# Group norm inside the attention and an output projection that begins with the heads' transposes

**Trace summary.** The page is one execution under the profiler, slowest core; times in us unless marked ns, Lnnn a source line. Parts: engine busy times, 40 slices in busy tenths (PEclk is TensorE's granted clock), DMA queues, the critical chain, the costliest instruction groups (busy, mean ns, idle before and its releaser), DMA issues. The chain is left out here.

```text
span 2439.5 us, 34223 instructions
## 1 busy us (share of the span) xinstructions
PE 2290.7 (94%) x14016; PEld 1486.1 (61%) x14016; DVE 956.1 (39%) x1774; ACT 640.8 (26%) x1031; POOL 114.0 (5%) x133
## 2 busy tenths in 40 slices
PE   6999999999999999999999998999999999889998
PEld 4866543334444444444478555678888877558997
DVE  2355321112211111111233656654344454657654
ACT  2433100001100000001142444342122252444433
POOL 0010000000000000000000023200000100111001
PEclk9999999999999999999999999999999999989999
DMA  9567699999999999999933443232332324435652
GB/s 306 173 209 272 253 405 428 429 428 427 429 429 428 429 429 428 429 429 428 371 107 128 158 137 116 76 99 70 117 104 77 104 78 143 160 118 140 189 170 91
DMA packets 264157, 606.02 MB, mean 248 GB/s; under 512 B 9809, under 2 KB 227921, under 8 KB 239345
## 3 DMA queue, kind: packets, MB, share of 16 engines
q1 hardware_dynamic: 264048, 604.48, 65.5%
HBM read 603.39 MB, written 1.05 MB: 248 GB/s over the span
## 5 line engine op out<-in xcount | busy, mean ns | idle before, releaser
L2027 PE MATMUL banks<-moe_ring,moe_x 128*64 128x512 f32 (+1 forms) x1920 | 351.1, 613 | 41.9 <-DMA moe_ring<-in_w_mlp 41.9
L2027 PEld LDWEIGHTS banks<-moe_ring,moe_x 128*64 128x64 f32 (+1 forms) x1920 | 116.9, 129 | 264.7 <-issue 263.9
L2239 DVE SCALAR_TENSOR_TENSOR res<-banks,mod,res 128x256 f32<-128x256 f32 x136 | 59.6, 479 | 519.4 <-PE banks L2048 501.5
L2590 PE MATMUL banks<-ff_xhi,ff_whi 128*128 128x512 f32 (+1 forms) x704 | 238.1, 338 | 7.1 <-DVE ff_xlo L2489 6.4
L2590 PE MATMUL banks<-ff_xhi,ff_wlo 128*128 128x512 f32 (+1 forms) x704 | 237.0, 337 | 0.0
L2590 PE MATMUL banks<-ff_xlo,ff_whi 128*128 128x512 f32 (+1 forms) x704 | 237.0, 337 | 0.0
L567 DVE TENSOR_TENSOR ff_wlo<-ring,ff_whi 128x2048 fp32r<-128x2048 f32 (+2 forms) x72 | 152.1, 2112 | 97.2 <-ACT ff_whi L558 94.8
L2132 ACT COPY moe_x<-banks 128x256 f32<-128x256 f32 x68 | 25.4, 374 | 595.3 <-PE banks L1987 595.3
L558 ACT CAST ff_whi<-ring 128x2048 fp32r<-128x2048 f32 (+2 forms) x72 | 126.5, 1757 | 124.8 <-PE banks L2622 118.3
L2590 PEld LDWEIGHTS banks<-ff_xhi,ff_whi 128*128 128x128 f32 x704 | 134.0, 190 | 24.0 <-DVE ff_xlo L2489 6.4
L2590 PEld LDWEIGHTS banks<-ff_xlo,ff_whi 128*128 128x128 f32 x704 | 133.9, 190 | 13.9
(11 more groups left out here) (445 smaller groups left out, 3558.8 us busy)
## 6 DMA issues: line engine op xcount, KB each, us to landing
moe_ring<-in_w_mlp SPq DMA_DIRECT2D x128, 2048.0 KB, 17.0
ring<-in_w_mlp SPq DMA_DIRECT2D x64, 2048.0 KB, 15.7
ring<-in_w_ada SPq DMA_DIRECT2D x144, 512.0 KB, 4.7
ring<-in_w_ffn_in SPq DMA_DIRECT2D x88, 512.0 KB, 5.0
ring<-in_w_in SPq DMA_DIRECT2D x60, 512.0 KB, 4.5
ring<-in_w_out SPq DMA_DIRECT2D x24, 512.0 KB, 4.5
ring<-in_w_ffn_out SPq DMA_DIRECT2D x32, 384.0 KB, 3.1
ring<-in_w_ffn_out SPq DMA_DIRECT2D x16, 512.0 KB, 4.4
```

The source lines that it names most:

```text
L2027: mm = nc.tensor.matmul(u_bank[o][c:c + n_cols, :], x[:, 2 * kk + r, c:c + n_cols], self.moe_piece(2 * kk + m)[:, at:at + 512], start=Fals ...
L2239: return nc.vector.scalar_tensor_tensor(r, source, self.mod[:, 5, d, 0:1], r, ALU.mult, ALU.add)
L2590: mm = nc.tensor.matmul(bank[:, 0:width], w[:, k, :], xp[:, k, :], start=(k == 0 and term == 0), stop=(k == KC - 1 and term == 2))
```

**Old kernel.**

| what | value |
|---|---|
| time before, median of 3 runs (lowest, highest) | 2449.18 us (2449.15, 2449.81) |
| span of the profiled execution | 2439.5 us |
| TensorE busy over the span | 2290.7 us (94%) |
| VectorE, ScalarE busy | 956.1 us (39%), 640.8 us (26%) |
| 170 to 190 us (attention): TensorE, VectorE, ScalarE busy, granted clock, DMA | 18.66, 13.21, 9.57 us, 1.00, 268 GB/s |
| 211 to 221 us (group norm): the same | 8.79, 7.42, 5.58 us, 1.00, 170 GB/s |
| 221 to 232 us (projection's start): the same | 10.00, 8.44, 7.59 us, 0.84, 394 GB/s |
| 232 to 246 us (projection): the same | 14.00, 5.77, 1.91 us, 1.00, 361 GB/s |
| 340 to 400 us (experts): TensorE busy, DMA | 58.79 us, 428 GB/s |

**Computes.**

```python
y = jnp.concatenate([y_conv, y_sb, y_fox], axis=-1)
y = _rms(y.reshape(b, s, D_MIX // HEAD_DIM, HEAD_DIM)).reshape(b, s, D_MIX) * out_norm_g
x = x + gate1 * (y @ w_out)

h2 = rms_norm(x, norm2_g) * (1 + scale2) + shift2
return x + gate2 * moe_ffn(h2, router_w, router_b, w_mlp1, b_mlp1, w_mlp2, b_mlp2)
```

**Patch.** The stage `group_norm` and the stage of transposes ahead of it are gone. The norm of the heads' outputs is made with tokens on partitions, on `ytok`, inside the attention: for each pair of finished heads a square, a sum over 64 features and a scale and offset on VectorE (`tile_sums`), Ln and Exp on ScalarE (`tile_root`), and a product on VectorE (`tile_times`). The last pair of each kind follows the interleaved strands. The convolution's two feature chunks are normalized in a fourth strand of 24 slots. The three side chunks of `group_norm` join the side strand, which now has fifteen. ScalarE makes the high part of the projection's first weight chunk in slot 17 of the fourth strand, GpSimd its low part. The projection (`mixed_project`) begins with twelve transposes of `ytok`; high and low parts of the input are made from them with the gain applied on the way.

```diff
@@ -425,10 +431,10 @@
                     .then_inc(self.landed[n % SLOTS], 16)
         self.next_issue = end
 
-    def plan_use(self, groups, whole=()):
-
-
-        v, split, first = self.sums_ready.count, self.lo_ready.count, self.next_use
+    def plan_use(self, groups, whole=(), opened=0):
+
+
+        v, split, first = self.sums_ready.count, self.lo_ready.count - opened, self.next_use
         for x, g in enumerate(groups):
             v += g
             self.done_at.append(v)
...
@@ -984,6 +990,8 @@
                 pe.wait_ge(self.stick_probs.sem, self.stick_probs.at(j + 1))
                 if j >= 1:
                     pe.wait_ge(self.stick_copied.sem, self.stick_copied.at(j))
+                else:
+                    pe.wait_ge(self.conv_scaled.sem, self.conv_scaled.at(1))
                 for b in range(3):
                     mm = nc.tensor.transpose(across[:, P * b:P * b + P], bufs["probs"][:, j % 2, P * b:P * b + P], ident)
                 mm.then_inc(self.stick_turned.sem, self.stick_turned.one())
...
@@ -1029,6 +1037,10 @@
                 dve.wait_ge(self.stick_mixed.sem, self.stick_mixed.at(j + 1))
                 nc.vector.tensor_copy(heads[j]["out"], summed[:, 0:2 * HD].rearrange("p (t d) -> p t d", d=HD))\
                     .then_inc(self.stick_taken.sem, self.stick_taken.one())
+                if j in (2, 4):
+                    self.tile_sums(dve, bufs["tiles"], 0, j // 2 - 1, self.stick_taken.at(j))
+                if j in (3, 5):
+                    self.tile_times(dve, bufs["tiles"], 0, (j - 3) // 2)
             yield
 
     def sticks_scalar(self, act, heads, bufs):
...
@@ -1058,6 +1070,8 @@
                 act.wait_ge(step.sem, step.count)
                 nc.scalar.activation(sf, sf, ACT.Ln, bias=1.0).then_inc(self.stick_mass.sem, self.stick_mass.one())
             yield
+            if i in (5, 7):
+                self.tile_root(act, bufs["tiles"], 0, (i - 5) // 2)
             yield
 
     def units_tensor(self, pe, units, bufs):
...
@@ -1114,6 +1128,10 @@
                 dve.wait_ge(self.dve_step.sem, self.dve_step.count)
                 nc.vector.tensor_scalar(units[j]["out"], summed[:, 0:HD], part, None, ALU.mult)\
                     .then_inc(self.mixed_taken.sem, self.mixed_taken.one())
+                if j in (4, 8):
+                    self.tile_sums(dve, bufs["tiles"], 1, j // 4 - 1, self.mixed_taken.at(j))
+                if j in (6, 10):
+                    self.tile_times(dve, bufs["tiles"], 1, (j - 6) // 4)
             yield
 
     def units_scalar(self, act, units, bufs):
...
@@ -1139,22 +1157,66 @@
                     act.wait_ge(self.mixed.sem, self.mixed.at(j - 1))
                 nc.scalar.copy(bufs["turned"][:, j % 2, 0:n], across[:, 0:n])\
                     .then_inc(self.turned_copied.sem, self.turned_copied.one())
+                if i in (7, 11):
+                    self.tile_root(act, bufs["tiles"], 1, (i - 7) // 4)
             yield
 
-    def attention(self, heads, units, side):
+    def tile_of(self, tiles, kind, c):
+
+        at = 3 * P * kind + P * c
+        return tiles["y"][:, :, at:at + P].rearrange("p t (h d) -> p t h d", d=HD)
+
+    def tile_sums(self, dve, tiles, kind, c, taken):
+
+
+        nc, step = self.nc, self.dve_step
+        y, sq, ms = self.tile_of(tiles, kind, c), tiles["squares"][:, kind, :, :, :], tiles["ms"][:, kind, c, :, :]
+        counter = (self.stick_taken, self.mixed_taken)[kind]
+        dve.wait_ge(counter.sem, taken)
+        nc.vector.tensor_tensor(sq, y, y, ALU.mult).then_inc(step.sem, step.one())
+        dve.wait_ge(step.sem, step.count)
+        nc.vector.reduce_sum(ms, sq, AX_X).then_inc(step.sem, step.one())
+        dve.wait_ge(step.sem, step.count)
+        nc.vector.tensor_scalar(ms, ms, 1.0 / HD, EPS_RMS, ALU.mult, ALU.add)\
+            .then_inc(self.tile_summed[kind].sem, self.tile_summed[kind].one())
+
+    def tile_root(self, act, tiles, kind, c):
+
+        ms = tiles["ms"][:, kind, c, :, :]
+        act.wait_ge(self.tile_summed[kind].sem, self.tile_summed[kind].at(c + 1))
+        self.nc.scalar.activation(ms, ms, ACT.Ln).then_inc(self.act_step.sem, self.act_step.one())
+        act.wait_ge(self.act_step.sem, self.act_step.count)
+        self.nc.scalar.activation(ms, ms, ACT.Exp, scale=-0.5)\
+            .then_inc(self.tile_rooted[kind].sem, self.tile_rooted[kind].one())
+
+    def tile_times(self, dve, tiles, kind, c):
+
+        y, ms = self.tile_of(tiles, kind, c), tiles["ms"][:, kind, c, :, :]
+        dve.wait_ge(self.tile_rooted[kind].sem, self.tile_rooted[kind].at(c + 1))
+        self.nc.vector.tensor_tensor(y, y, ms.unsqueeze(3).to_broadcast([P, 2, 2, HD]), ALU.mult)\
+            .then_inc(self.tile_normed[kind].sem, self.tile_normed[kind].one())
+
+    def attention(self, heads, units, side, side_next, ytok, bufs_out, x_out):
 
 
 
 
 
         nc = self.nc
-        n_sticks, n_units, n_side = 2 * (len(heads) + 2), 2 * (len(units) + 2), 4 * side["chunks"] + 1
+        n_sticks, n_units = 2 * (len(heads) + 2), 2 * (len(units) + 2)
+        n_side, n_conv = 4 * (side["chunks"] + side_next["chunks"]) + 2, 24
+        n_out = self.next_use
         with ExitStack() as ctx, self.stage() as block:
             sticks = {n: self.sb("b1s_" + n, [P, 2, 3 * P], ctx=ctx) for n in ("soft", "logits", "probs", "turned")}
             sticks.update({n: self.sb("b1s_" + n, [P, 3 * P], ctx=ctx) for n in ("kept", "hidden", "carried")})
             bufs = dict(probs=self.sb("b1u_probs", [P, 2, S], ctx=ctx), turned=self.sb("b1u_turned", [P, 2, S], ctx=ctx),
                         peak=self.sb("b1u_peak", [P, 2], ctx=ctx), mass=self.sb("b1u_mass", [P, 4], ctx=ctx),
                         part=self.sb("b1u_part", [P, 2], ctx=ctx))
+            tiles = dict(y=ytok, squares=self.sb("b1_squares", [P, 2, 2, 2, HD], ctx=ctx),
+                         ms=self.sb("b1_tile_ms", [P, 2, 3, 2, 2], ctx=ctx))
+            sticks["tiles"] = bufs["tiles"] = tiles
+            csq = self.sb("b1_csq", [P, 2, S], ctx=ctx)
+            yc = self.h[:, 0:2, 0:S]
 
             @block.gpsimd
             def _(pool):
...
@@ -1165,27 +1227,106 @@
                 nc.gpsimd.memset(sticks["carried"][:, :], 1.0).then_inc(self.pool_step.sem, self.pool_step.one())
                 pool.wait_ge(self.pool_step.sem, self.pool_step.at(1))
                 nc.gpsimd.memset(sticks["carried"][:, P - 1:P], 0.0).then_inc(ready.sem, ready.one())
+                self.pool_low(pool, bufs_out, n_out)
 
             @block.tensor
             def _(pe):
+                def conv_norm():
+                    for slot in range(n_conv):
+                        if slot == 1:
+                            pe.wait_ge(self.conv_squared.sem, self.conv_squared.at(1))
+                            for c in range(2):
+                                mm = nc.tensor.matmul(self.bank[1][:, S * c:S * c + S], self.tab("halves"), csq[:, c, :], start=True,
+                                                      stop=True, skip_group_check=True)
+                            mm.then_inc(self.conv_summed.sem, self.conv_summed.one())
+                        yield
+
+                def both():
+                    yield from self.sides_tensor(pe, side)
+                    yield from self.sides_tensor(pe, side_next)
+
                 self.alternate((self.sticks_tensor(pe, heads, sticks), n_sticks), (self.units_tensor(pe, units, bufs), n_units),
-                               (self.sides_tensor(pe, side), n_side))
+                               (both(), n_side), (conv_norm(), n_conv))
+                self.keep_warm(self.bank[0], 4, 512)
 
             @block.sync
             def _(sp):
                 self.refill(sp, SLOTS)
                 self.moe_load(sp, EARLY[0], EARLY[0] % 2)
-                self.refill(sp, side["chunks"] - SLOTS)
+                self.refill(sp, side["chunks"] + side_next["chunks"] - SLOTS)
 
             @block.vector
             def _(dve):
+                def conv_norm():
+                    for slot in range(n_conv):
+                        if slot == 0:
+                            nc.vector.tensor_tensor(csq[:, :, :], yc, yc, ALU.mult)\
+                                .then_inc(self.conv_squared.sem, self.conv_squared.one())
+                        if slot == 3:
+                            dve.wait_ge(self.conv_summed.sem, self.conv_summed.at(1))
+                            nc.vector.tensor_scalar(csq[:, :, :], self.bank[1].rearrange("p (c t) -> p c t", t=S), 1.0 / HD, EPS_RMS, ALU.mult, ALU.add)\
+                                .then_inc(self.conv_scaled.sem, self.conv_scaled.one())
+                        if slot == 18:
+                            dve.wait_ge(self.conv_rooted.sem, self.conv_rooted.at(1))
+                            for c in range(2):
+                                op = nc.vector.scalar_tensor_tensor(yc[:, c, :], yc[:, c, :], self.vec("out_norm_g")[:, c:c + 1],
```

(178 more changed lines are left out.)

84 lines of the change are left out of this document (18 added, 66 removed).

**After the run.** The kernel needs nearly the same time, 0.35% more.

With the change the kernel takes 2450.32 us (median of 18 runs, 2446.08 to 2465.34); the kernel before took 2442.77 us in the 18 runs beside them (2436.30 to 2450.05). The ratio is 1.0035 with a 95% interval of 1.0022 to 1.0048: slower by about 8 us. The profiled execution of the kernel after has a span of 2455.4 us.

A forecast was written before the change was run, and what follows sets the result against it. A chain of short stages, with TensorE nearly always busy in the attention, was taken as the bound. About 14 us gained less about 11 us of new cost gave 3 us faster, 2446 us, 8 times in 10 between 2440 and 2452.

The forecast's parts named there:

- What bounds the stage: In the attention TensorE is shown busy for 18.66 of 20 us, so what is added there costs time.
- The gain behind the attention, 14 us: Last head output to projection's first product: 19.6 us becomes about 5.5 us, first weight split (1.90 us) leaves the path.
- the forecast 5.5 us: Left behind the attention: last pairs' sums, roots and products 3.5 us, a stage change 0.6 us, twelve transposes 1.5 us.
- Three chunks, 5.2 us: In the attention: twelve side chunks cost TensorE 14.3 + 6.3 us, so three added ones cost about 5.2 us.
- The wait for the weights, 4 us: At slot 17 of 24 ScalarE stands some 4 us for the projection's weights, TensorE behind it for most of that.
- a gain nearer 8 us: Case at the weight split: if the weights arrive before ScalarE asks, the gain is nearer 8 us.
- The norm's own work and its in-order waits, 2 us: In the attention: the convolution's sums and waits behind extra VectorE and ScalarE work add about 2 us.
- The clock: At the projection's start: the gap's loss of TensorE clock (0.84 before) grows, as part of the 2456 us case.
- The strongest other side: Weights' wait and in-order root waits stretch attention by 20 us, gap's clock loss grows: 2456 us; slower by over 0.2%: 0.15.
- passes to the end unchanged: Expert layers stream at 428 GB/s and start after projection and routing, so a gain there should reach the end unchanged.

**Why the prediction was wrong.**

The forecast was 2446 us, 3 us faster, as a gain of 14 us behind the attention less 11 us of new cost in it. Measured were 2450.32 us against 2442.77 us beside it, slower by 0.35% (0.22% to 0.48%). That 2450.32 us lies within the forecast's 2440 to 2452 us is luck: the forecast started from 2449.18 us, the median of three runs, 6.4 us above the median of the eighteen runs beside the change.

**The main cause.** The three side chunks (pieces of the modulation weights that TensorE multiplies on the side) that the change puts among the attention's interleaved strands cost far more than their work, and so the attention grew by more than the end of it gained. From the first scores to the last head output, the stretch called the strands here, it took 60.7 us before and 83.9 us after, a growth of 23.2 us against a gain of 14.7 us behind it. Moving just these chunks among the strands of the kernel before lengthened that stretch by 12.8 us and the time by 16.4 us (2460.35 against 2443.94 us). Taking them out of the strands of the changed kernel, together with the weight split that depends on their ring slots, and running both behind gave strands of 65.2 us and a time of 2443.13 us, level with the kernel before. So the same work in another order is not slower. How much of this is the chunks' and how much the split's was not separated in the changed kernel, and the chunks' own 16.4 us of time are not explained by the strands alone (see what stays open).

**What bounds the stage.** That TensorE bounds the attention, and that what is added there costs time, was right: before the change TensorE is shown busy for 57.8 of the strands' 60.7 us. But the prediction treated added work as a sum of durations on one engine, at full clock. Of the 23.2 us of growth, 16.0 us are longer busy time of TensorE and 7.2 us are waits.

**The gain behind the attention, 14 us.** Right: from the last head output to the projection's first product 19.9 us became 5.3 us (starts to starts), 14.7 us less. The last pairs' norm, the stage change and the transposes took the forecast 5.5 us almost exactly.

**Three chunks, 5.2 us.** This is the term that failed. It was worked out from TensorE's busy time on twelve chunks (14.3 + 6.3 us), all at full clock, and put the chunks' effect on the clock and on the order of the rest at nothing. With the chunks alone, added among the strands of the kernel before, the strands grew by 12.8 us. TensorE, VectorE and ScalarE run each their own fixed order, and pieces are dealt out by the number in each strand. With 62 pieces where there were 49, a VectorE copy that TensorE's next chunk needs came to stand behind a chain of five operations of the stick-breaking heads. TensorE's waits for such copies rose from 0.5 us to 3.4 us with the chunks alone and to 4.7 us with the change, and 2 us behind the second of them its clock was granted at 0.50 where it had been 1.00. With the chunks alone these waits took the place of others: TensorE's idle time grew by only 0.5 us in all (2.9 to 3.4 us), its busy time by 12.3 us, with 13.7 us at half clock. An estimate is half of that plus the 5.2 us of work, about 12 us. By this estimate the work was priced about rightly; what was left out is the clock that fell once the order had changed.

**The wait for the weights, 4 us.** The mechanism was right and the size too small: ScalarE, forecast to stand some 4 us, stood for 8.80 us, and TensorE, forecast for most of 4 us, for 5.32 us behind it. The load of the projection's weights was issued at 208.6 us, when ScalarE had been asking since about 204.7 us. The forecast had the two meet, by counting pieces; TensorE, which frees the ring slot, was in fact some 4 us behind. But the wait is not shown to be the main cause. Asking for the weights later took it away and gave 2456.81 us, no better; for weights that arrive in time the prediction had named a gain nearer 8 us. The low part of the weights, on GpSimd, then collided with the last norm on VectorE: one product took 4.24 us instead of 0.42. So what the wait alone costs was not isolated.

**The norm's own work and its in-order waits, 2 us.** Smaller than the chunks, but more than forecast: with the three chunks and the weight split behind the strands, the strands had the norm in them, but for the last pairs', and were 4.6 us longer than before (65.2 against 60.7 us). Leaving nearly all of it out of the changed kernel brought 2447.50 us, 3 us less, and left the strands at 83.4 us. Where the weights were also asked for later, leaving it out brought more: strands of 75.9 against 85.9 us and a time of 2449.14 against 2456.81 us. So its price depends on what else stands in the order, and no single number is shown.

**The clock.** The prediction feared it only in the gap at the projection's start. There it was 0.84 before, and the fall came inside the attention instead: from 145 to 260 us 3.4 us at half clock became 20.5 us, all of it in the strands. TensorE's work does get longer there: the twelve transposes ahead of the projection took 1.50 us at full clock and 2.79 us in a run where the clock was down. Filling TensorE's idle time in the changed kernel with useless matmuls held the clock at 1.00 through the strands. They became 4.7 us shorter (79.1 us), the stretch from the first scores to the first expert product 3.4 us, and the time was 2450.50 us, no better. So the clock is not the whole of it: 18.4 of the 23.2 us of growth were left. Its full price is not shown, as the useless matmuls took 8.7 us of TensorE and shortened its idle time by only 4.6 us.

The Trainium skill, "TensorE: Matmul & The Clock Gate", section "What's actually happening", says that the throttled clock is the default and that activity releases it; the trace agrees, as the clock was 1.00 from 144 to 244 us once the idle stretches were filled. The same page of the Trainium skill, section "HAM oscillation — how this bites in real kernels", takes half of the throttled time as its price; an estimate by this section of the Trainium skill is that the fill gives back about 10 us of the strands (half of 20.5 us), where the filled kernel gave back 4.7 us, with the fill's own work in it.

**The strongest other side.** The prediction named one: the weights' wait and in-order waits on the norm's roots stretching the attention by 20 us, and the clock's loss in the gap behind it growing, for 2456 us. The 23.2 us came near it in size, but mostly not for these reasons: with the norm left out the strands stayed at 83.4 us, with the weights asked for later they were 85.9 us, and with both 75.9 us. The part that it does not name, the chunks with the clock that fell among them, was the largest.

**What stays open.** With the three chunks placed behind the strands of the kernel before, the strands were as short as before (60.7 us), yet the time was 2461.86 us, as high as with the chunks among them. So the strands alone do not settle the time. Some 10 us of that lie behind the expert layers in unchanged code (1233.9 against 1224.0 us in one execution each). The traces show these as TensorE's clock: the same 7386 matmuls kept it busy for 9.6 us longer, with 60.4 us at half clock against 42.9 us. Why the clock falls more often there is not shown. The changed kernel's own profiled execution has 1230.4 us there, with 53.3 us at half clock. That a gain or loss ahead of the expert layers passes to the end unchanged, as the prediction had it, therefore holds only to within some 10 us in any one execution. One execution per kernel was profiled, so the lengths have no interval.

**What to carry to other kernels.**

A strand that is interleaved by counts can cost more than its work when it grows: look up, for each engine, which operation its producer now stands behind, keep the copies that the bounding engine waits for ahead of long chains, and look at the granted clock behind the new waits. Work that is freed from a short serial stage need not go among the strands: behind them it made the changed kernel 7.2 us faster, but in the kernel before it was no better there (2461.86 against 2460.35 us), so try both. Take the time before from as many runs as the time after. A prefetch that an engine asks for in the middle of a shared order needs its buffer to be free well before, by the time at which the slowest engine frees it, not by the count of pieces.

**What the runs showed of the hardware that was not expected.**

VectorE's products of two operands in SBUF stood while GpSimd subtracted: 4.24 and 3.43 us instead of 0.42 us, in two kernels, each ending just after GpSimd's 4.5 us operation (227.22 us against 226.94 us in the kernel whose weights were split later). A VectorE reduction out of PSUM beside the same GpSimd operation was not lengthened (0.42 us in the changed kernel, at 217.60 us, with GpSimd at work from 215.51 to 220.02 us). The Trainium skill, "SBUF — State Buffer", section "Who interferes with whom", says that a product with both inputs in SBUF contends with GpSimd's reads; the trace agrees, with 4.24 us.

What a fall of TensorE's clock to half costs differed. In the part behind the expert layers, TensorE's idle time was 68.9 to 70.3 us in all ten profiled executions, and 17.5 us more at half clock went with 9.9 us more time. In the attention, where TensorE also waits for other engines, taking away 20.5 us at half clock by filling its idle time gave back 4.7 us. And the mean granted clock differs from run to run of one kernel: the 18 runs of the changed kernel have 0.972 to 0.981, with 2465.34 us at the lowest and 2446.08 us at the highest, so that one profiled execution can lie several microseconds off the median, as that of the changed kernel does (2457.24 us against 2450.32 us).
